# Compressed attention scores computed as keys by tokens in four column groups, masked by VectorE, turned back, and normalised in PSUM

### What is the reference?

```python
def compress(k, pos, w1, w2):
    blocks = k[:, :, cidx, :] + pos
    flat = blocks.reshape(B, G, n_cmp, CMP_LEN * Dh)
    return jax.nn.gelu(flat @ w1) @ w2

kc = compress(k_cmp, pos_ck, w_ck1, w_ck2)
vc = compress(v_cmp, pos_cv, w_cv1, w_cv2)
s_c = jnp.einsum('bgrqd,bgnd->bgrqn', q, kc) * scale
valid_c = (starts + CMP_LEN - 1)[None, :] <= t[:, None]
p_c = masked_softmax(s_c, valid_c)
o_cmp = jnp.einsum('bgrqn,bgnd->bgrqd', p_c.astype(vc.dtype), vc)
...
return g[..., 0:1] * o_cmp + g[..., 1:2] * o_slc + g[..., 2:3] * o_win
```

### Which lines change?

The scores are computed with the compressed keys as the stationary operand: four matmuls, one for each head pair, write 32 rows each of one tile of 128 rows by 256 tokens. VectorE adds the mask (now stored in that layout) on the way to SBUF. One chunk later TensorE turns the two halves back. Row maxima, subtraction, exponential, sums and factors then work in PSUM; only the last product writes SBUF. The place of one pair's turn, of some weight roundings of ScalarE and of `hidden_exp(1)` moves.

```diff
-TURNED = {c + (4 if p == 10 else 2): p for c, p in SCORED.items()}
-WEIGHED = {c + {9: 4, 10: 3, 11: 3}.get(p, 1): p for c, p in TURNED.items()}
-GATES_TURNED, HID0_TURNED, KC_DONE, CMP_SCORED, CMP_TURNED = 7, 25, 27, 29, 32
+TURNED = {c + (5 if p == 10 else 2): p for c, p in SCORED.items()}
+WEIGHED = {c + {9: 4, 10: 2, 11: 3}.get(p, 1): p for c, p in TURNED.items()}
+GATES_TURNED, HID0_TURNED, KC_DONE, CMP_SCORED, CMP_BACK, CMP_TURNED = 7, 25, 27, 29, 30, 32
...
# TensorE
-                    out = claim(pe, L, "cmp_s")
+                    out = claim(pe, L, "cmp_st")
...
-                    pe.matmul(out[:, 0:256], ident, c_("cmpmask"), start=True, stop=False, skip_group_check=True)
+                    for r in range(4):
+                        mm = pe.matmul(out[32 * r:32 * r + 32, 0:SEQ], m2("kc", 32), qraw[:, r * SEQ:(r + 1) * SEQ], start=True, stop=True,
+                                       skip_group_check=True)
+                    full(L, "cmp_st", mm)
+
+                def scores_back():
+
+                    out = claim(pe, L, "cmp_s")
+                    wait_drained(pe, L, "cmp_st")
                     for T in range(NT):
-                        for r in range(4):
-                            c = (T * 4 + r) * 32
-                            mm = pe.matmul(out[:, c:c + 32], qraw[:, r * SEQ + T * P:r * SEQ + (T + 1) * P], m2("kc", 32),
-                                           start=False, stop=(T == 1 and r == 3), skip_group_check=True)
+                        mm = pe.transpose(out[:, T * P:(T + 1) * P], m2("cpT", 256)[:, T * P:(T + 1) * P], ident)
                     full(L, "cmp_s", mm)
...
-                    pe.wait_ge(ev("cmp_probs"), L.one)
+                    wait_drained(pe, L, "cmp_s")
...
# ScalarE
+                    if c - 1 == CMP_BACK:
+                        act.wait_ge(ev("cmp_max"), L.one)
+                        scores = psum(L, "cmp_s")[:, 0:256]
+                        nc.scalar.activation(scores, scores, ACT.Exp, scale=SCALE).then_inc(ev("cmp_exp"), 1)
+                    if c - 1 == HID1_TURNED:
+                        hidden_exp(1)
+                    ahead = AHEAD + (LAST[M3] <= c <= CMP_SCORED)
+                    if c >= AHEAD and c != CMP_SCORED and c + ahead < MIX2 + AHEAD and FFN_SLOTS + c + ahead not in L.whole:
...
# VectorE
+                s3, s_part = psum(L, "cmp_s")[:, 0:256].rearrange("p (g n) -> p g n", n=16), psum(L, "cmp_s")[:, 256:272]
...
+                    if c - 1 == CMP_SCORED:
+                        wait_full(dve, L, "cmp_st")
+                        drained(L, "cmp_st", dve.tensor_tensor(m2("cpT", 256), psum(L, "cmp_st")[:, 0:256], c_("cmpmask"), ALU.add))
+                    if c - 1 == CMP_BACK:
+                        wait_full(dve, L, "cmp_s")
+                        own.link(dve.tensor_reduce(s_part, s3, AX, ALU.max))
+                        own.link(dve.tensor_scalar(cmx, s_part, NEG / 10, None, ALU.max))
+                        dve.tensor_tensor(s3, s3, bc(cmx.unsqueeze(2), [P, 16, 16]), ALU.subtract).then_inc(ev("cmp_max"), 1)
...
+                    if c - 2 == CMP_BACK:
+                        dve.wait_ge(ev("cmp_exp"), L.one)
+                        own.link(dve.tensor_reduce(s_part, s3, AX, ALU.add))
+                        own.link(dve.tensor_scalar(s_part, s_part, 1.0, None, ALU.max))
+                        own.link(dve.reciprocal(s_part, s_part))
+                        by_head = lambda ap: ap.rearrange("p (t r g) -> p t r g", t=NT, r=4)
+                        own.link(dve.tensor_tensor(by_head(cfac), by_head(s_part), g4[:, :, 0:8].rearrange("p t (g r) -> p t r g", g=2), ALU.mult))
+                        drained(L, "cmp_s", dve.tensor_tensor(cs.rearrange("p (g n) -> p g n", n=16), s3, bc(cfac.unsqueeze(2), [P, 16, 16]), ALU.mult))
                     if c - 1 == HID0_TURNED:
                         gelu(0)
                     if c - 1 == HID1_TURNED:
                         gelu(1)
...
-    put("cmpmask", np.where(seen, 0, NEG).reshape(P, 256))
+    by_token = np.where(seen, 0, NEG).reshape(P, NT, 4, 32)
+    put("cmpmask", by_token.transpose(2, 3, 1, 0).reshape(P, 256))
```

More of the change, by code:

```diff
@@ L224, in second_turns @@
             t.add(("rot", ROTATE[c]), 7)
-        for at, name, bank in ((GATES_TURNED, "gatesT", 7), (HID0_TURNED, ("hidT", 0), 7), (KC_DONE, "kc", 7), (CMP_SCORED, "cmp_s", 2),
+        for at, name, bank in ((GATES_TURNED, "gatesT", 7), (HID0_TURNED, ("hidT", 0), 7), (KC_DONE, "kc", 7), (CMP_SCORED, "cmp_st", 7), (CMP_BACK, "cmp_s", 2),
                                (CMP_TURNED, "cmp_pt", 2), (HID1_TURNED, ("hidT", 1), 1), (VC_DONE, "vc", 0),
@@ L353, in build @@
             ("P", 2304), ("pt", 1536), ("nm", 8), ("rowsum", 8), ("fac", 8),
-            ("cmx", 16), ("csum", 16), ("cfac", 16)])
+            ("cmx", 16), ("cfac", 16)])
         def m1(name, width):
@@ L1235, in second_mixer @@
                         compressed_scores()
+                    if c == CMP_BACK:
+                        scores_back()
                     if c == CMP_TURNED:
@@ L1533, in second_mixer @@
                         hidden_exp(0)
-                    ahead = AHEAD + (c >= LAST[M3])
-                    if c >= AHEAD and c + ahead < MIX2 + AHEAD and FFN_SLOTS + c + ahead not in L.whole:
+                    if c - 1 == CMP_BACK:
[6 more added lines that the diff above has]
+                    if c >= AHEAD and c != CMP_SCORED and c + ahead < MIX2 + AHEAD and FFN_SLOTS + c + ahead not in L.whole:
                         split_hi(L, FFN_SLOTS + c + ahead)
@@ L1542, in second_mixer @@
                         taken(Q1)
[L1543 to L1547, removed]
                     if c - 1 == CMP_TURNED:
@@ L2029, in second_mixer @@
                 g4 = gate.rearrange("p (t n) -> p t n", t=NT)
-                cs, cmx, csum, cfac = m2("cs", 256), m2("cmx", 16), m2("csum", 16), m2("cfac", 16)
+                cs, cmx, cfac = m2("cs", 256), m2("cmx", 16), m2("cfac", 16)
+                s3, s_part = psum(L, "cmp_s")[:, 0:256].rearrange("p (g n) -> p g n", n=16), psum(L, "cmp_s")[:, 256:272]
                 def pair_maxima(p):
@@ L2179, in second_mixer @@
                         gelu(1)
[L2180 to L2194, removed]
                     if c in SCORED:
```

### Where does the old version spend its time?

The page is one execution under the profiler, slowest core; times in us unless marked ns, Lnnn a source line. Parts: engine busy times, 40 slices in busy tenths (PEclk is TensorE's granted clock), DMA queues, the critical chain, the costliest instruction groups (busy, mean ns, idle before and its releaser), DMA issues.

```text
span 2110.0 us, 35552 instructions
## 1 busy us (share of the span) xinstructions
PE 2073.1 (98%) x12440; PEld 1782.1 (84%) x12440; DVE 797.6 (38%) x1762; ACT 1084.4 (51%) x1871; POOL 1580.5 (75%) x668
## 2 busy tenths in 40 slices
PE   8999999999999999999999999899999999989998
PEld 7888988888888898888888888688888888868887
DVE  2223744223322564322332256532233225663223
ACT  5445545445554544544554467454455446745454
POOL 7888846888788775688888883468888888346886
PEclk9999999999999999999999999999999999999999
DMA  6555533555555443455545553435555555243553
GB/s 246 188 188 178 175 121 132 187 189 190 179 189 181 171 168 123 150 186 189 192 173 185 189 175 110 180 130 189 189 190 179 180 188 179 105 180 135 189 189 114
DMA packets 100851, 362.39 MB, mean 172 GB/s; under 512 B 11808, under 2 KB 12448, under 8 KB 100640
## 3 DMA queue, kind: packets, MB, share of 16 engines
q1 hardware_dynamic: 100336, 359.97, 48.9%
q10 hardware_dynamic: 432, 1.28, 0.2%
HBM read 360.16 MB, written 1.05 MB: 171 GB/s over the span
## 4 chain that ended last, share of the span: by engine, by line
PE 95%; DVE 3%; ACT 1%; issue 1%; DMA 1%; ACTq 0%; SPq 0%; DVEq 0%; POOLq 0%
PE twin L591 30%; PE twin L595 19%; PE twin L653 9%; PE twin L655 9%; PE twin L654 9%; PE twin L593 4%; PE twin L594 4%; PE twin L708 1%; PE twin L637 1%; PE twin L638 1%; PE twin L765 1%; PE twin L639 1%; PE twin L771 1%; PE twin L782 1%; PE twin L838 0%
## 5 line engine op out<-in xcount | busy, mean ns | idle before, releaser
L561 POOL TENSOR_TENSOR wlo<-raw,whi 128x1024 fp32r<-128x1024 f32 x664 | 1580.3, 2408 | 514.0 <-ACT whi L1259 513.7
L1259 ACT CAST whi<-raw 128x1024 fp32r<-128x1024 f32 x664 | 678.2, 1052 | 95.0 <-PE twin L655 44.2
L595 PE MATMUL twin<-turned,wlo 128*128 128x256 f32 x1952 | 549.5, 282 | 0.0
L591 PE MATMUL twin<-turned,whi 128*128 128x512 f32 x1344 | 480.0, 399 | 1.2 <-DVE turned L1633 1.2
L591 PE MATMUL twin<-early,whi 128*128 128x512 f32 x1344 | 479.9, 398 | 0.5
L595 PE MATMUL twin<-early,wlo 128*128 128x256 f32 x1536 | 431.2, 281 | 0.0
L1693 DVE TENSOR_TENSOR twin<-twin,mix 128x512 f32<-128x512 f32 x168 | 117.5, 699 | 757.3 <-ACT mix L1318 757.3
L595 PEld LDWEIGHTS twin<-turned,wlo 128*128 128x128 f32 x1952 | 370.8, 190 | 3.4
L1318 ACT COPY mix<-twin 128x512 f32<-128x512 f32 x168 | 98.8, 588 | 437.8 <-PE twin L595 437.8
L591 PEld LDWEIGHTS twin<-turned,whi 128*128 128x128 f32 x1344 | 253.1, 188 | 63.7 <-issue 1.6
L591 PEld LDWEIGHTS twin<-early,whi 128*128 128x128 f32 x1344 | 252.5, 188 | 64.2 <-issue 2.1
(11 more groups left out here) (283 smaller groups left out, 2133.7 us busy)
## 6 DMA issues: line engine op xcount, KB each, us to landing
raw<-in_w_dram SPq DMA_DIRECT2D x680, 512.0 KB, 3.2
con<-in_con_dram ACTq DMA_DIRECT2D x1, 1177.5 KB, 8.1
x<-in_x_dram SPq DMA_DIRECT2D x2, 512.0 KB, 7.2
out_dram<-xs SPq DMA_DIRECT2D x4, 256.0 KB, 2.7
mix<-in_last_gain_dram SPq DMA_DIRECT2D x1, 512.0 KB, 4.1
par<-in_par_dram SPq DMA_DIRECT2D x2, 208.0 KB, 4.1
par<-in_par_dram SPq DMA_DIRECT2D x2, 154.0 KB, 3.1
con<-in_con_dram ACTq DMA_DIRECT2D x1, 64.0 KB, 4.0
```

What stands on the lines that cost most here:

```text
L561: nc.gpsimd.tensor_tensor(wlo[:, place, :], raw[:, place, :], whi[:, place, :].bitcast(F32), ALU.subtract).then_inc(split_done, 1)
L591: pe.matmul(out, hi, both.rearrange("p c n -> p (c n)"), start=start and k == 0, stop=False, skip_group_check=True)
L595: mm = pe.matmul(out[:, 0:SEQ], lo, both[:, 0, :], start=False, stop=stop and k == KD - 1, skip_group_check=True)
L1259: nc.scalar.copy(whi[:, place, :], raw[:, place, :]).then_inc(hi_done, 1)
```

### How fast was the old version?

| what | value |
|---|---|
| time, median of 3 runs | 2110.82 us (2109.69 to 2112.42) |
| profiled execution: its own time, its span | 2111.8 us, 2110.0 us |
| TensorE, ScalarE, GpSimd, VectorE busy | 98%, 51%, 75%, 38% |
| granted TensorE clock, mean | 0.995 |
| first layer of the second block: mask matmul (line 1161) begins | 1347.16 us |
| the last score pass (line 1165) ends, the next work begins | 1349.49 us |
| the subtraction in the softmax, 256 columns out of PSUM (line 2185) | 0.42 us |
| other layer: granted clock from 1888 to 1896 us, TensorE busy in it | 0.60, 5.73 us |

### What was expected?

TensorE waiting for VectorE, and the clock lost by that, was taken to bound the kernel. Waits 10, clock 6.5 and TensorE's work 2 were summed to 18.5 to 21 us saved: 2090 us, range 2084 to 2099.

### What happened to the run time?

New time over old: 0.9894, so faster.

| | before | after |
|---|---|---|
| median | 2111.01 us (2109.69 to 2112.42) | 2088.44 us (2088.12 to 2089.36) |
| ratio, 95% interval | | 0.9894 (0.9877 to 0.9911) |
| span of the profiled execution | 2110.0 us | 2086.3 us |
| mean granted clock | 0.995 | 0.998 |

The change takes off 22.6 us.

The account below looks back on a forecast made before the run.

Parts of the forecast that it names:

- VectorE's operations between SBUF tiles are slow while GpSimd splits weights, and in PSUM they take 0.2 to 0.5 us: VectorE's softmax: SBUF-to-SBUF product of 256 columns takes 2.53 us beside GpSimd's splits; in PSUM each operation 0.2 to 0.5 us.
- TensorE's waits shrink to a few tenths before the values' product: TensorE's three waits on VectorE, 5.2 us in one layer, about 6 in the other, go but for a remainder of 1.
- The clock gives back about 4 and 2.5 us: Behind the waits, granted clock 0.58 over 8 us; its return saves about 4 us, 2.5 in the other layer.
- TensorE's own work falls by about 1 us a layer: Mask and sixteen score passes (2.3 us) become eight passes (0.64 us) plus 0.41 us turns: about 1 us less a layer.
- A stall on the way scores, mask, turn back, as the strongest rival: Round trip stalls TensorE about 2 us a layer, old waits stay, clock falls earlier: about 2118 us; chance of slower 0.03.
- to 21: Upper end of the summed saving, 18.5 to 21 us, given for 10 + 6.5 + 2, all on the path.

### Why was the prediction right, and where its sum was off?

The main cause of the 22.6 us is that the compressed softmax left SBUF. With that alone, on the old scores in their old places, the kernel took 2094.79 us, 16.4 us less than before; with everything of the change but that, 2099.55 us, 11.1 us more than the changed kernel. (The two shares, 16.4 us and 2111.14 - 2099.55 = 11.6 us, add up to more than the gain because each shortens the same waits.)

The steps of the prediction, each in a few words, and what was measured:

- VectorE's operations between SBUF tiles are slow while GpSimd splits weights, and in PSUM they take 0.2 to 0.5 us. Right for the steps that the time hung on; beside a PSUM operand all took 0.17 to 0.43 us. The product of 256 columns went from 2.53 to 0.42 us, the factors of 16 columns from 2.01 to 0.17. They are held to the end of GpSimd's instruction under way: with the splits issued in halves of 1.3 us the two took 1.45 and 0.93 us, each ending just behind the start of GpSimd's next instruction, and beside an idle GpSimd the same product took 0.42 us out of SBUF. This fits the Trainium skill, page "SBUF — State Buffer", section "Who interferes with whom", which says that a VectorE instruction with two SBUF inputs contends with a GpSimd instruction that reads SBUF, that one with at most one SBUF input outside the two-port modes does not, and that the loser of the shared pair of ports fully blocks. The trace agrees on both sides: 0.42 us with one input in PSUM, 2.53 us with both in SBUF. Too wide in one point: the row sum and the reciprocal between SBUF tiles were not slow (0.42 and 0.25 us). And the slow operations are not all that made VectorE late: in the first layer of the kernel before, the softmax starts 2.01 us behind TensorE's first output matmul, since VectorE first waits for a rounding of ScalarE that had itself waited for weights to land; in the changed kernel it is 1.51 us.
- TensorE's waits shrink to a few tenths before the values' product. Right: the three waits on VectorE (before the values' hidden units are turned, before the probabilities are turned, before the values' product) fell from 11.4 us in the two layers (5.22 and 6.17) to 1.1, a gain of 10.3 where 10 had been put.
- The clock gives back about 4 and 2.5 us. Right in kind, and near in size. From the first output matmul to the product of compressed probabilities and values, the first layer needs 10.79 us in place of 20.01; 4.68 of the 9.22 are waits, and 4.5 are left for matmuls at the lower clock, 1.7 of them ahead of the probabilities' turn and 2.8 behind the values' product. In the other layer, measured to the output matmul behind that product, it is 8.69 - 5.61 = 3.1 us, but only 2.6 of it lies where the clock was down (from the values' product on, 5.93 us became 3.32); the other 0.5 us are short gaps beside the waits, in windows with a granted clock of 1.00. The granted clock is 1.00 throughout these stretches in the changed kernel, against 0.58 and 0.60 behind the last waits before. With the waits kept and filled by idle matmuls, the clock held and the kernel took 2106.38 us, so 4.8 us of this is there without any shorter wait; the 1.7 us ahead of the probabilities' turn are not among them, since quicker matmuls there only make the wait behind them longer.
- TensorE's own work falls by about 1 us a layer. Mis-sized. From the chunk ahead of the scores to the first output matmul both layers need 2.99 us in place of 4.70, 1.7 us less: the eight passes in four column groups take 0.61 us, as priced, but they replace 2.3 us, and the turns of 0.44 us overlap the matmuls behind them, where they had been added in full: the first output matmul starts 0.19 us behind the first turn. The Trainium skill, page "TensorE: Matmul & The Clock Gate", section "Part 3: Packing small matmuls — row/col tiling", says that matmuls on separate tiles of the array run at the same time; the trace agrees: eight passes of 0.379 us each lie within 0.61 us, so they start 0.03 us apart on average, where eight passes of as many columns over the whole array (line 1200) lie within 1.89 us, 0.22 us apart.
- Left out of the sum: the turn of one score pair's probabilities had stood 0.81 us a layer waiting for ScalarE. The change moves it by a chunk. That move alone brought the kernel before from 2110.84 to 2108.28 us, and undoing it in the changed kernel cost 2.5 us (2090.90).
- A stall on the way scores, mask, turn back, as the strongest rival: it did not come. The mask addition took 0.42 us and TensorE had 1.4 us of other work meanwhile.

By the traces the sum is 10.3 of waits, 7.1 of clock, 0.5 of gaps beside the waits, 3.4 of TensorE's work and 1.6 of the moved turn: 22.9 us. The prediction's terms make 18.5, and the "to 21" behind them has no term of its own; the forecast of 2090 us uses that upper end. That it fell within 1.6 us of the result is in part luck: an allowance that was not worked out stood in for the moved turn and the mis-sized work of TensorE. The spans differ by 23.7, of which 0.8 is the first load of the input (8.0 us waited before, 7.2 after), no part of the change.

### What carries over to other kernels?

Where GpSimd streams long two-input operations over SBUF, a VectorE product of two SBUF tiles, or a comparison from SBUF to SBUF, can be held for up to one GpSimd instruction, whatever its size: 16 columns took 2.01 us beside instructions of 2.35. Give such an operation a PSUM operand if it lies on a path that another engine waits for. If it can't have one, shorter GpSimd instructions lower the longest hold, at a price: halved splits brought 5.4 us where PSUM brought 16.4, and TensorE then waited 2.1 us for splits. And price a wait of TensorE with the matmuls behind it: here 10.3 us of waits that went brought back about 7 us of clock as well.

### What had not been expected of the hardware

- The kind of operation matters, not only where its operands lie. In the same SBUF-only chain, beside running splits, the reciprocal of 16 columns took 0.25 us and the row sum over 256 columns 0.42 us, while the comparison with a constant on 16 columns took 0.93 to 1.55 us.
- The clock fell in the first layer of the kernel before behind a single wait of 1.73 us, though TensorE had been busy for 10.92 of the 11 us ahead of it (granted 1.00 from 1354 to 1356 us, 0.77 in the next 2 us, then 0.50). In the other layer a wait of 0.96 us in the same place left it at 1.00, and it fell only behind the next, of 3.12 us; with the one pair's turn moved, a wait of 1.48 us in the first layer left it at 1.00 too, and it fell behind the next, of 2.97 us. No run shows what sets the border between these waits.
- Cost of the clock and of the waits don't add up: slow matmuls ahead of a wait that another engine ends cost nothing, since with the clock kept up by idle matmuls those matmuls took 3.33 us in place of 5.04, and filling and wait together 3.1 us in place of 1.40.
